# Prompt attention with two heads side by side in the array's columns, long rows first

## The chip, the core and the metric

The kernel runs on one core of a Trainium2 chip. The metric is the device time of one execution in microseconds (us), the median over several runs. Engines: TensorE (PE; its weight loads are listed as PEld), VectorE (DVE), ScalarE (ACT), GpSimd (POOL), SyncE (SP, which issues transfers).

## The reference

One inference step of a two-layer decoder: multi-head latent attention with a gated convolutional feed-forward block, then a state-space layer with another one, for 1024 prompt tokens and 8 x 4 sampled tokens. The change touches the attention of the prompt tokens: 8 heads, 96 channels for queries and keys, 64 for values, causal, all in float32:

```python
def causal_attend(q, k, v, q_pos, k_pos):
    s = jnp.einsum('...qhd,...khd->...hqk', q, k).astype(jnp.float32) * (QK_HEAD ** -0.5)
    mask = k_pos[None, :] <= q_pos[:, None]
    s = jnp.where(mask, s, jnp.finfo(jnp.float32).min)
    p = jax.nn.softmax(s, axis=-1).astype(v.dtype)
    return jnp.einsum('...hqk,...khd->...qhd', p, v)
...
    o = jnp.moveaxis(ob, 0, 1).reshape(b, s, N_HEADS * V_HEAD)
    return o @ w_out, ckv, kpe
```

## The kernel before

The program is a chain of blocks; in each, every engine has its own instruction list, and semaphores order them. `project` makes queries, keys and values: `qT` and `kT` hold 96 channels on the partitions and 1024 tokens in the free dimension per head, `v_all` holds tokens on the partitions. On the way it multiplies queries by the product of both norm gains (`g_qk[:, 2:3]`). `attend_prompt` then attends over the prompt, `attend_cache` over the paged cache for the sampled tokens, and `add_attention` multiplies by the output weights and adds into the residual.

In `attend_prompt` a row is one head's block of 128 queries (index i, from 0 to 7) against its i+1 blocks of 128 keys. Heads follow one another, and the rows of a head go from the shortest to the longest. Row by row:

- TensorE, `score`: queries (copied per head into `q_h` by GpSimd) against keys, up to 512 columns at a time, into one of two score buffers in PSUM.
- VectorE, `row_top`: adds the causal mask to the last block, takes the maximum, multiplies it by minus the scale (line L998).
- ScalarE, `exponentials`: the exponential of scaled scores less the maximum into one of four `probs` buffers, with their sum in `mass`.
- TensorE, `turns`, two rows later: transposes each 128 x 128 block, in groups of up to four, into one of two `turn` buffers in PSUM.
- `keep_probsT`: the groups are copied to `probsT`, in turn by VectorE (L1010) and ScalarE (L1070).
- TensorE, `values`, three rows later: the turned probabilities are the stationary operand (128 columns), the 64 value columns the moving one; the sum over key blocks lies in `out` with queries on the partitions.
- VectorE, `keep_out`: multiplies by the reciprocal of the mass (L1015, L1018) into `o_all`, tokens on the partitions.

A float32 product shows as two records in the trace, a transpose as one. Two heads are written out, the other six run in a loop of two. TensorE also makes `cached_queries` for the next block between the first two rows, and GpSimd, with small pieces on the other engines, prepares the state layer (`prep`) between its copies of queries; ScalarE's piece (`functions`) needs other activation tables.

`add_attention` begins with nine groups of four transposes that bring `o_all` and the sampled tokens' `o_new` to channels on the partitions; ScalarE rounds them (`oT_hi`), VectorE takes the remainder (`oT_lo`), both then split the weights (`w_hi`, `w_lo`), and each output block m is the sum over four k of nine products in reduced precision.

Two other places already use parts of the array's columns: the cached attention's value product (L1378) writes four strips of 32 columns in turn, and the state layer's `state_inputs` (L2809, L2811) two halves of 64 columns, the same `tile_position=(0, 64 * a)` as in the change.

## Time and profile before

| | |
|---|---|
| median of 3 runs | 3085.6 us (3081.18 to 3086.36) |
| profiled execution | 3082.6 us, its span 3080.8 us |
| busy over the span | TensorE 96%, weight loads 90%, VectorE 61%, ScalarE 31%, GpSimd 12% |
| mean granted clock of TensorE | 0.974 |
| prompt attention, first score to last product | 227.06 to 415.80 us |

Spans are from the first to the last instruction; the profiled execution's own time is 1.8 us longer than its span. Busy times count overlapped records once, and the duration of a matmul record is longer than its distance to the next one. The granted clock is 1.00 at 2.4 GHz and 0.50 at 1.2 GHz.

### The profile page before, as it was taken

Reading aid. Unit: us, or ns where it says so; the run is one execution under the profiler, and the core shown is the slowest. Engines: PE = TensorE matmul, PEld = TensorE weight load, DVE = VectorE, ACT = ScalarE, POOL = GpSimd, SP = SyncE. Lnnn points to the kernel's source line nnn. Section 1 sums busy time; section 2 is a strip of 40 time slices with the busy share of each in tenths; the row PEclk is TensorE's granted clock in tenths of the full one; section 3 lists DMA queues with packets and bytes.
Section 4 is the critical chain, followed back from the end, with each engine's and each line's share of the span. In section 5 each row is a group of like instructions: output and inputs, shape, how many; then the busy total and the mean of one; then the engine's idle time right before and its main releaser. Section 6 shows DMA issues by size and latency. Waiting matters only on the chain. (4 is left out here: it accounts for less than half of the span.)

```text
span 3080.8 us, 54233 instructions
## 1 busy us (share of the span) xinstructions
PE 2943.2 (96%) x19232; PEld 2764.0 (90%) x19232; DVE 1890.9 (61%) x3655; ACT 958.4 (31%) x1611; POOL 370.8 (12%) x396
## 2 busy tenths in 40 slices
PE   8979989999998999999999989999989999999998
PEld 5647779989997899999999988989989999999998
DVE  3446767777775566666666666882246566666665
ACT  3434445555553322222222232222122222222221
POOL 1003200000000000000000017650000000000000
PEclk9989999999998999999999998999999999999999
DMA  3010012222221111111111124343111111111111
GB/s 111 28 22 2 35 52 80 75 76 70 75 75 37 41 49 42 52 43 48 41 54 41 34 78 111 81 107 123 49 58 49 42 41 54 41 48 42 53 35 69
DMA packets 262259, 174.34 MB, mean 57 GB/s; under 512 B 77977, under 2 KB 247658, under 8 KB 261818
## 3 DMA queue, kind: packets, MB, share of 16 engines
q1 hardware_dynamic: 261882, 171.85, 19.1%
q8 instruction: 102, 1.67, 0.2%
q14 instruction: 83, 0.68, 0.1%
q10 hardware_dynamic: 192, 0.13, 0.0%
HBM read 149.49 MB, written 22.29 MB: 56 GB/s over the span
## 5 line engine op out<-in xcount | busy, mean ns | idle before, releaser
L1650 PE MATMUL f_up<-h_hi,f_wu_hi 128*128 128x352 f32 x2112 | 460.4, 326 | 16.8 <-DVE h_lo L2164 15.1
L1650 PE MATMUL f_up<-h_hi,f_wu_lo 128*128 128x352 f32 x2112 | 457.5, 324 | 0.0
L1650 PE MATMUL f_up<-h_lo,f_wu_hi 128*128 128x352 f32 x2112 | 457.4, 325 | 0.0
L1650 PEld LDWEIGHTS f_up<-h_hi,f_wu_hi 128*128 128x128 f32 x2112 | 361.6, 190 | 18.0 <-issue 15.7
L1650 PEld LDWEIGHTS f_up<-h_hi,f_wu_lo 128*128 128x128 f32 x2112 | 364.6, 189 | 0.0
L1650 PEld LDWEIGHTS f_up<-h_lo,f_wu_hi 128*128 128x128 f32 x2112 | 361.1, 189 | 0.0
L2077 ACT ACTIVATE f_conv<-f_u_row,f_taps 128x1056 f32<-128x1056 f32 x88 | 111.8, 1270 | 754.5 <-DVE f_u_row L2194 754.5
L2263 DVE TENSOR_TENSOR resid<-resid,f_down 128x352 f32<-128x352 f32 x528 | 271.7, 519 | 110.9 <-PE f_down L2023 107.8
L2023 PE MATMUL f_down<-f_a_hi,f_wd_hi 128*128 (+1 forms) x960 | 318.2, 331 | 6.6 <-DVE resid L2263 5.9
L2023 PE MATMUL f_down<-f_a_hi,f_wd_lo 128*128 (+1 forms) x960 | 310.7, 324 | 0.0
L2023 PE MATMUL f_down<-f_a_lo,f_wd_hi 128*128 (+1 forms) x960 | 310.3, 323 | 0.0
L2194 DVE TENSOR_TENSOR f_u_row<-f_up,inv 128x1056 f32<-128x1056 f32 x88 | 110.6, 1256 | 310.0 <-PE f_up L1650 295.5
L1958 POOL TENSOR_TENSOR f_wd_lo<-raw,f_wd_hi 128x1024 fp32r<-128x1024 f32 x40 | 95.6, 2391 | 1304.9 <-ACT f_wd_hi L2068 1304.9
L2224 DVE SCALAR_TENSOR_TENSOR f_conv<-f_u_row,f_taps,f_conv 128x512 f32<-128x512 f32 x176 | 205.8, 1200 | 11.7 <-issue 2.7
L2023 PEld LDWEIGHTS f_down<-f_a_hi,f_wd_hi 128*128 128x128 f32 x960 | 181.0, 189 | 22.5 <-DVE resid L2263 15.0
L2210 DVE SCALAR_TENSOR_TENSOR f_conv<-f_u_row,f_taps,f_conv 128x512 f32<-128x512 f32 x176 | 129.1, 765 | 106.4 <-ACT f_u_new L2079 106.4
L2023 PEld LDWEIGHTS f_down<-f_a_lo,f_wd_hi 128*128 128x128 f32 x960 | 181.7, 189 | 0.0
L2023 PEld LDWEIGHTS f_down<-f_a_hi,f_wd_lo 128*128 128x128 f32 x960 | 181.2, 189 | 0.0
L1441 ACT ACTIVATE ca_sq<-ca_kn 128x512 f32<-128x512 f32 x256 | 152.0, 594 | 78.5 <-PE ca_kn L1351 78.5
L1554 DVE TENSOR_REDUCE ca_ssum<-ca_sq 128x8 f32<-128x512 f32 x256 | 173.7, 679 | 0.0
L1349 PE MATMUL ca_kn<-ca_wa_hi,ca_cT_hi 128*128 128x256 f32 x512 | 150.1, 307 | 9.5 <-DVE ca_scores L1553 8.9
L1351 PE MATMUL ca_kn<-ca_wb_hi,ca_cT_hi 128*128 128x288 f32 x512 | 141.5, 299 | 0.0
(428 smaller groups left out, 5609.1 us busy)
## 6 DMA issues: line engine op xcount, KB each, us to landing
f_wu<-ffn_w_up SPq DMA_DIRECT2D x86, 512.0 KB, 3.8
ca_cache<-cache_ckv SPq DMA_DIRECT2D x256, 128.0 KB, 2.0
raw<-ffn_w_down SPq DMA_DIRECT2D x44, 512.0 KB, 4.4
raw<-ssm_w_out SPq DMA_DIRECT2D x16, 512.0 KB, 3.9
s_spill<-resid SPq DMA_DIRECT2D x8, 528.0 KB, 10.9
s_u<-sm_ut SPq DMA_DIRECT2D x8, 528.0 KB, 2.7
resid<-s_spill SPq DMA_DIRECT2D x8, 528.0 KB, 8.3
pj_xb<-x_prompt SPq DMA_DIRECT2D x8, 512.0 KB, 3.6
```

What stands on the lines that cost most here:

```text
L1349: nc.tensor.matmul(kn[:, p % 2, 0, 0:HALF], c[:, p // 2 % 2, p % 2, k * P:(k + 1) * P], wa[:, k, :], start=(x == 0 and k == 0), stop=(x == ...
L1351: mm = nc.tensor.matmul(kn[:, p % 2, 1, 0:HALF + QC], c[:, p // 2 % 2, p % 2, k * P:(k + 1) * P], wb[:, s, k, :], start=(x == 0 and k == 0 ...
L1441: nc.scalar.activation(sq[:, p % 2, :].rearrange("p (a c) -> p a c", a=2), kn[:, p % 2, :, 0:HALF], ACT.Square).then_inc(sq_done, 1)
L1554: nc.vector.tensor_reduce(ssum[:, b % 2, p, :], sq[:, p % 2, :].rearrange("p (h d) -> p h d", h=H), AXX, ALU.add).then_inc(ss_done, 1)
L1650: mm = nc.tensor.matmul(out(c), w, x(c), start=(first and n == 0), stop=(last and n == 2))
L1958: nc.gpsimd.tensor_tensor(lo[:, jj, :], wd[:, :], hi[:, jj, :], ALU.subtract).then_inc(wd_lo_done, 1)
L2023: mm = nc.tensor.matmul(down[:, x % 2, 0:CH], w[:, jj, m * P:(m + 1) * P], a[:, chunk(c)], start=(jj == 0 and q == 0), stop=(jj == GJ - 1 ...
L2077: nc.scalar.activation(conv[:, half, :], u_row[:, half, 2:], ACT.Identity, bias=taps[:, 3, bass.ds(t, 1)], scale=taps[:, 2, bass.ds(t, 1)])
L2194: nc.vector.tensor_tensor(u_row[:, half, 2:].rearrange("p (c n) -> p c n", c=NCH), up[:, half, :, 0:CH], inv[:, :].rearrange("p (c n) -> p ...
L2210: nc.vector.scalar_tensor_tensor(out=c[:, own], in0=u_row[:, half, own.start + 1:own.stop + 1], scalar=w[1], in1=c[:, own], op0=ALU.mult, ...
L2224: nc.vector.scalar_tensor_tensor(out=c[:, own], in0=u_row[:, half, own], scalar=w[0], in1=c[:, own], op0=ALU.mult, op1=ALU.add)
L2263: nc.vector.tensor_tensor(cur, cur, down[:, x % 2, 0:CH], ALU.add).then_inc(added, 1)
```

## The change

Heads are taken in pairs, and a step is one row block of both heads; the row blocks of a pair go from the longest to the shortest. `score` reads the queries directly, which `project` has multiplied by minus the scale as well, so that VectorE takes the minimum of masked scores (`row_least`) and the exponential its difference. `values` makes the 64 value columns stationary and the turned probabilities moving; the two heads of a pair write the upper and the lower 64 partitions of `out`, from the left and the right half of the array's columns, in turn. The output has channels on the partitions, so the inverse masses, which lie along the queries' partitions, are spread: VectorE multiplies the identity by them (`set_diagonal`), TensorE multiplies ones by that (`spread`), ScalarE copies the result (`keep_inverse`), VectorE multiplies the output by it (`keep_out`). All copies of turned probabilities are ScalarE's. GpSimd no longer copies queries and runs its preparation in one piece; `functions` stands in ScalarE's step 4, `inverse` in VectorE's step 8. All 32 steps are written out. `add_attention` transposes only `o_new`, and splits output and weights by k in turn. The diff, cut to its core:

```diff
-            nc.gpsimd.tensor_tensor(g_qk[:, 2:3], g_qk[:, 0:1], g_qk[:, 1:2], ALU.mult).then_inc(wq_scaled, 1)
+            nc.gpsimd.tensor_tensor(g_qk[:, 2:3], g_qk[:, 0:1], g_qk[:, 1:2], ALU.mult)
+            pool.drain()
+            nc.gpsimd.tensor_scalar(g_qk[:, 3:4], g_qk[:, 2:3], -SCALE, None, ALU.mult).then_inc(wq_scaled, 1)
...
+                gain = g_qk[:, 2:3] if n == TS else g_qk[:, 3:4]
+                nc.scalar.activation(dst, turn[0:QKH, :, 0:n], ACT.Copy, scale=gain).then_inc(q_kept, 1)
...
+            prep.first_power(pool)
+            prep.discrete(pool)
+            prep.phases(pool)
+            prep.aged_states(pool)
...
+        def rows_at(s):
+            return NQ - 1 - s % NQ
...
+            def values(s):
+                i = rows_at(s)
+                if s == 1:
                     pe.wait_ge(qc_kept, KK)
-                if not isinstance(n, int) or n >= 2:
-                    pe.wait_ge(o_kept, n - 1)
+                if s >= 2:
+                    pe.wait_ge(o_kept, s - 1)
                 for x, (j, m) in enumerate(groups[i]):
-                    pe.wait_ge(pt_kept, h * GT + before[i] + x + 1)
+                    pe.wait_ge(pt_kept, first_group[2 * s + 1] + x + 1)
                     for y in range(m):
-                        mm = nc.tensor.matmul(out[:, i % 2, 0:VH], probsT[:, i % 2, j + y, :],
-                                              v_all[:, j + y, bass.ds(h * VH, VH)],
-                                              start=(j + y == 0), stop=(j + y == i))
+                        for a in range(2):
+                            rows = slice(a * VH, (a + 1) * VH)
+                            h = head_of(2 * s + a)
+                            mm = nc.tensor.matmul(out[rows, s % 2, 0:P], v_all[:, j + y, h * VH:(h + 1) * VH],
+                                                  probsT[:, s % 2, a, j + y, :], start=(j + y == 0), stop=(j + y == i),
+                                                  tile_position=(0, rows.start))
                 mm.then_inc(o_done, 1)
+            def spread(s):
+                pe.wait_ge(diag_done, 2 * s + 2)
+                for a in range(2):
+                    rows = slice(a * VH, (a + 1) * VH)
+                    mm = nc.tensor.matmul(out[rows, s % 2, P:2 * P], ones[:, 0:VH], diag[:, (2 * s + a) % 4, :], start=True, stop=True,
+                                          tile_position=(0, rows.start))
+                mm.then_inc(inv_spread, 1)
...
+            for s in range(STEPS + 2):
+                for a in range(2):
+                    if s < STEPS:
+                        score(2 * s + a)
+                    if s == 0:
+                        cached_queries(a)
+                    if 1 <= s <= STEPS:
+                        turns(2 * s - 2 + a)
+                if s >= 2:
+                    values(s - 2)
+                    spread(s - 2)
...
+                nc.vector.tensor_reduce(least[:, n % 2:n % 2 + 1], scores[:, n % 2, 0:(i + 1) * P], AXX, ALU.min).then_inc(least_done, 1)
+            def inverse_mass(s):
+                dve.wait_ge(p_done, 2 * s + 2)
+                nc.vector.reciprocal(inv[:, s % 2, :], mass[:, s % 2, :]).then_inc(mass_done, 1)
                 dve.drain()
-                nc.vector.tensor_scalar(top[:, i % 2:i % 2 + 1], top[:, 2 + i % 2:3 + i % 2], -SCALE, None, ALU.mult).then_inc(top_done, 1)
-            def keep_probsT(h, i):
-                n = h * NQ + i
-                for x, (j, m) in enumerate(groups[i]):
-                    if (before[i] + x) % 2 == 0:
-                        dve.wait_ge(p_turned, h * GT + before[i] + x + 1)
-                        if x == 0 and (not isinstance(n, int) or n >= 2):
-                            dve.wait_ge(o_done, n - 1)
-                        if not isinstance(h, int) or h * GT + before[i] + x > 0:
-                            dve.wait_ge(pt_kept, h * GT + before[i] + x)
-                        nc.vector.tensor_copy(probsT[:, i % 2, j:j + m, :], turn[:, 0, 0:m, :]).then_inc(pt_kept, 1)
-            def keep_out(h, i):
-                n = h * NQ + i
-                dve.wait_ge(p_done, n + 1)
-                nc.vector.reciprocal(inv[:, i % 4:i % 4 + 1], mass[:, i % 4:i % 4 + 1]).then_inc(mass_done, 1)
-                dve.drain()
-                dve.wait_ge(o_done, n + 1)
-                nc.vector.tensor_scalar(o_all[:, i, bass.ds(h * VH, VH)], out[:, i % 2, 0:VH],
-                                        inv[:, i % 4:i % 4 + 1], None, ALU.mult).then_inc(o_kept, 1)
+            def set_diagonal(n):
+                if n >= 4:
+                    dve.wait_ge(inv_spread, n // 2 - 1)
+                nc.vector.tensor_scalar(diag[:, n % 4, :], ident[:, :], inv[:, n // 2 % 2, n % 2:n % 2 + 1], None, ALU.mult).then_inc(diag_done, 1)
+            def keep_out(s):
+                hp, i = s // NQ, rows_at(s)
+                dve.wait_ge(o_done, s + 1)
+                dve.wait_ge(inv_kept, s + 1)
+                nc.vector.tensor_tensor(oT[:, hp, i * P:(i + 1) * P], out[:, s % 2, 0:P], spread_inv[:, s % 2, :], ALU.mult).then_inc(o_kept, 1)
...
+            for s in range(STEPS + 2):
+                for a in range(2):
+                    if s < STEPS:
+                        row_least(2 * s + a)
+                    if a == 0 and 1 <= s <= STEPS:
+                        inverse_mass(s - 1)
+                    if 1 <= s <= STEPS:
+                        set_diagonal(2 * s - 2 + a)
+                    if s == 0 and a == 1:
                         keep_cached_queries()
-                    if i > 1 or not first:
-                        keep_probsT(*back(h, i, 2))
-                    if i > 2 or not first:
-                        keep_out(*back(h, i, 3))
-            head(0, True)
-            head(1, False)
-            prep.inverse(dve)
-            with dve.Fori(1, H // 2) as hp:
-                head(hp * 2, False)
-                head(hp * 2 + 1, False)
-            keep_probsT(H - 1, NQ - 2)
-            keep_out(H - 1, NQ - 3)
-            keep_probsT(H - 1, NQ - 1)
-            keep_out(H - 1, NQ - 2)
-            keep_out(H - 1, NQ - 1)
+                    if s == NQ and a == 1:
+                        prep.inverse(dve)
+                if s >= 2:
+                    keep_out(s - 2)
...
+                    if s >= 2:
+                        act.wait_ge(o_done, s - 1)
+                    nc.scalar.activation(probsT[:, s % 2, n % 2, j:j + m, :], turn[:, g % 2, 0:m, :], ACT.Copy).then_inc(pt_kept, 1)
+            def keep_inverse(s):
+                act.wait_ge(inv_spread, s + 1)
+                if s >= 2:
+                    act.wait_ge(o_kept, s - 1)
+                nc.scalar.activation(spread_inv[:, s % 2, :], out[:, s % 2, P:2 * P], ACT.Copy).then_inc(inv_kept, 1)
...
+            for s in range(STEPS + 2):
+                for a in range(2):
+                    if 1 <= s <= STEPS:
+                        keep_probsT(2 * s - 2 + a)
+                    if s < STEPS:
+                        exponentials(2 * s + a)
+                if s == NQ // 2:
+                    prep.functions(act)
+                if s >= 2:
+                    keep_inverse(s - 2)
...
+            for k in range(KO):
+                mm = nc.tensor.transpose(turn[:, k, 0:TS], o_new[:, k * P:(k + 1) * P], ident[0:TS, 0:TS])
+            mm.then_inc(turned, 1)
+            pe.wait_ge(lo_done, 1)
             for m in range(KT):
                 if m >= 2:
                     pe.wait_ge(added, m - 1)
                 for k in range(KO):
                     if m == 0:
                         pe.wait_ge(w_low, k + 1)
+                        pe.wait_ge(lo_done, k + 2)
...
             for k in range(KO):
+                nc.scalar.activation(oT_hi[:, k, 0:TP], oT[:, k, :], ACT.Copy).then_inc(hi_done, 1)
                 nc.scalar.activation(w_hi[:, k, :], w[:, k, :], ACT.Copy).then_inc(w_split, 1)
...
             for k in range(KO):
+                dve.wait_ge(hi_done, k + 2)
+                nc.vector.tensor_tensor(oT_lo[:, k, 0:TP], oT[:, k, :], oT_hi[:, k, 0:TP], ALU.subtract).then_inc(lo_done, 1)
                 dve.wait_ge(w_split, k + 1)
                 nc.vector.tensor_tensor(w_lo[:, k, :], w[:, k, :], w_hi[:, k, :], ALU.subtract).then_inc(w_low, 1)
```

## Rows read from the trace of the kernel before

**Rows 1.** Busy us by stretch: one head, 344.0 to 366.2 (span, PE, PEld, DVE, ACT, POOL, clock, DMA).

```profile
344.00:366.20 22.20, 20.69 (x134) 16.00 (x134) 15.62 (x46) 8.53 (x21) 1.04 (x1) 1.00 0.00 0
```

**Rows 2.** Timeline of TensorE from one head's shortest row to the next (start, us).

```profile
341.01 0.44 PE L928 MATMUL pa_scores<-kT,pa_q_h 96*128 x2
...
345.04 1.04 PE L940 MATMUL pa_turn<-ident,pa_probs 128*128 128x128 f32 x8
345.92 1.67 PE L953 MATMUL pa_out<-v_all,pa_probsT 128*128 x14
347.43 0.86 PE L928 MATMUL pa_scores<-kT,pa_q_h 96*128 x2
...
359.71 1.94 PE L928 MATMUL pa_scores<-kT,pa_q_h 96*128 x4
361.48 0.82 PE L940 MATMUL pa_turn<-ident,pa_probs 128*128 128x128 f32 x6
...
363.20 0.44 PE L928 MATMUL pa_scores<-kT,pa_q_h 96*128 x2
```

**Rows 3.** Waits from 278 to 393 us: total, times, longest.

```profile
PE pa_turn L940 <- DVE pa_probsT L1010: 3.6, 5, 0.7
```

**Rows 4.** Timeline of VectorE and ScalarE in the prompt attention.

```profile
228.03 0.29 DVE L996 TENSOR_REDUCE pa_top<-pa_scores 128x1 f32<-128x128 f32 x1
...
349.61 0.58 ACT L1059 ACTIVATE pa_probs<-pa_scores,pa_top 128x384 f32<-128x384 f32 x1 [1.90 <-DVE pa_top L998]
...
358.06 0.59 ACT L1070 ACTIVATE pa_probsT<-pa_turn 128x512 f32<-128x512 f32 x1
...
359.72 0.15 DVE L998 TENSOR_SCALAR pa_top<-pa_top 128x1 f32<-128x1 f32 x1
359.91 1.01 ACT L1059 ACTIVATE pa_probs<-pa_scores,pa_top 128x896 f32<-128x896 f32 x1 [1.27 <-DVE pa_top L998]
...
360.82 0.19 ACT L1059 ACTIVATION_READ_ACCUMULATOR pa_probs<-pa_scores,pa_top 128x1 f32 x1
...
361.68 0.30 DVE L993 TENSOR_TENSOR pa_scores<-pa_scores,pa_mask 128x128 f32<-128x128 f32 x1 [0.45 <-PE pa_scores L928]
...
362.06 1.23 DVE L996 TENSOR_REDUCE pa_top<-pa_scores 128x1 f32<-128x1024 f32 x1
```

**Rows 5.** Timeline of TensorE, cached attention: value product in strips of 32 columns.

```profile
529.16 3.67 PE L1378 MATMUL ca_misc<-ca_cache,ca_shared 128*32 128x257 f32 x64
```

**Rows 6.** State layer: timeline of the two halves of 64 columns, busy times there.

```profile
2020.74 0.44 PE L2809 MATMUL sm_vin<-sm_u,sm_gain_t 128*64 128x128 f32 x4
2020.99 0.26 PE L2811 MATMUL sm_corner<-sm_u,sm_gain_t 128*64 128x8 f32 x4
...
2020.40:2023.20 2.80, 2.80 (x66) 2.78 (x65) 2.03 (x2) 1.83 (x4) 2.66 (x2) 1.00 0.74 128
```

**Rows 7.** Start and end of the prompt attention: timeline, and one stretch's granted clock.

```profile
227.06 0.49 PE L928 MATMUL pa_scores<-kT,pa_q_h 96*128 96x128 f32 x2 [0.69 <-ACT pa_tables L690]
...
230.11 3.62 PE L960 MATMUL pa_out<-qT_s,inv 64*128 64x32 f32 x16
...
252.16 1.28 ACT L699 ACT_TABLE_LOAD   x1
...
231.00:233.00 2.00, 2.00 (x11) 2.00 (x11) 0.17 (x2) 0.56 (x2) 1.23 (x6) 0.50 0.17 16
...
415.52 0.28 DVE L1018 TENSOR_SCALAR o_all<-pa_out,pa_inv 128x64 f32<-128x64 f32 x1 [1.44 <-PE pa_out L953]
```

**Rows 8.** Timeline of the output projection's start.

```profile
976.18 1.94 PE L1736 MATMUL ao_turn<-ident,o_all 128*128 128x128 f32 x8 [1.04 <-PEq L1108]
...
982.86 3.92 ACT L1757 ACTIVATE ao_w_hi<-w_out 128x1024 fp32r<-128x1024 f32 x4
...
983.97 4.63 DVE L1772 TENSOR_TENSOR ao_w_lo<-w_out,ao_w_hi 128x1024 fp32r<-128x1024 f32 x4
...
993.80 0.65 PE L1650 MATMUL ao_acc<-ao_oT_hi,ao_w_hi 128*128 128x352 f32 x3
```

More of the change, by code:

```diff
@@ L878, in attend_prompt @@
         groups = [[(j, min(4, i + 1 - j)) for j in range(0, i + 1, 4)] for i in range(NQ)]
-        before = [sum(len(g) for g in groups[:i]) for i in range(NQ)]
-        GT = sum(len(g) for g in groups)
-        prep = Preparation(nc, sb, sem, consts, EarlyInputs(o_all), scores)
+        def rows_at(s):
+            return NQ - 1 - s % NQ
+        first_group = list(itertools.accumulate([len(groups[rows_at(n // 2)]) for n in range(2 * STEPS)], initial=0))
+        prep = Preparation(nc, sb, sem, consts, EarlyInputs(keep["o_all"]), scores)
         block = ctx.enter_context(nc.Block())
@@ L1025, in keep_cached_queries @@
                                           out[:, 1, k * H * TS:(k + 1) * H * TS].rearrange("p (h b t) -> p b h t", h=H, b=NSEQ)).then_inc(qc_kept, 1)
-            def head(h, first):
-                for i in range(NQ):
-                    row_top(h, i)
-                    if first and i == KK - 1:
-                        keep_cached_queries()
-                    if i > 1 or not first:
-                        keep_probsT(*back(h, i, 2))
-                    if i > 2 or not first:
-                        keep_out(*back(h, i, 3))
@@ L1072, in head, with exponentials @@
-            def head(h, first):
-                for i in range(NQ):
-                    exponentials(h, i)
-                    if i > 1 or not first:
-                        keep_probsT(*back(h, i, 2))
-            prep.keep(act)
-            head(0, True)
-            prep.functions(act)
-            head(1, False)
-            with act.Fori(1, H // 2) as hp:
-                head(hp * 2, False)
-                head(hp * 2 + 1, False)
-            keep_probsT(H - 1, NQ - 2)
-            keep_probsT(H - 1, NQ - 1)
+            def exponentials(n):
+                i = rows_at(n // 2)
+                act.wait_ge(least_done, n + 1)
+                if n >= NPROBS:
+                    act.wait_ge(p_turned, first_group[n - NPROBS + 1])
+                if n >= 4:
+                    act.wait_ge(mass_done, n // 2 - 1)
+                nc.scalar.activation(probs[:, n % NPROBS, 0:(i + 1) * P], scores[:, n % 2, 0:(i + 1) * P], ACT.Exp,
+                                     bias=least[:, n % 2:n % 2 + 1], scale=-1.0, accum_out=mass[:, n // 2 % 2, n % 2:n % 2 + 1]).then_inc(p_done, 1)
@@ L1718, in add_attention @@
         block = ctx.enter_context(nc.Block())
-        def rows(b):
-            return TS if b == NB - 1 else P
         @block.sync
```

146 lines of the change are left out of this document (42 added, 104 removed).

## Prediction

> **What bounds the kernel now.** I read the page first, for the engines' shares of the whole span: TensorE is busy nearly all of it, so a stage counts by what its TensorE waits for or works on. Then the busy times by stretch, to price the stage that the change rewrites. One head of the prompt attention takes 22.20 us, TensorE is busy for 20.69 of them at full clock, VectorE for 15.62, ScalarE for 8.53 [rows 1]. The reader is to see that TensorE sets the pace and that ScalarE has room.
>
> The third view is the timeline of TensorE, where the distance from one start to the next is the price of a piece, since the durations of overlapped matmuls are longer than what they cost. Eight score rows of a head begin at 341.01 and those of the next head at 363.20: 22.2 us. The longest score row (four records of 512 columns) takes 361.48 - 359.71 = 1.77 us, 0.221 per block of 128 keys; eight transposes take 0.88, 0.110 each; fourteen records of the value product take 1.51, 0.108 each, and every block of a row has two of them (0.217) [rows 2]. A head has 36 blocks: 36 x (0.221 + 0.110 + 0.217) = 19.7 us. So 2.5 of the 22.2 us are gaps. The longest entry for TensorE in the list of waits is 3.6 us for VectorE's copies of turned probabilities, in 115 us (0.7 a head) [rows 3]; the rest are shorter waits and the places where one kind of piece follows another, 0.31 a row with all of them.
>
> **What the change does to TensorE.** Scores and transposes stay as they are. The value product is turned round: the values are the stationary operand (64 columns), the probabilities the moving one (128 columns), two heads use the left and the right half of the array. There are as many records as before (two per block and head); what one costs is the question on which the sum hangs. Alone, 128 moving columns cost 0.221 / 2 = 0.110 by the score rows, as much as now; the gain is there only if both halves run at once. No row shows this product, but two show its kind. In the cached attention 64 records of 257 columns, in four strips of 32 columns each, take 3.67 us, 0.057 each; alone each would take 0.222, so four run at once, and entering and leaving the strips costs no more than 3.67 - 64 x 0.0555 = 0.12 [rows 5]. In the state layer the two halves alternate exactly as here, four records of 128 columns and four of 8 columns at a time: 66 records in 2.80 us, 0.042 each, at full clock [rows 6]. One after another the four long ones alone would need 0.44 of the 0.34 that a set of eight takes. Bounds for a long record: 0.055 (two at once, nothing added) and 0.085 (the short ones free). I take 0.06, near the strips.
>
> New on TensorE is the spread of the inverse masses: per step of two rows four records of 128 columns, 4 x 0.06 = 0.24. Entering and leaving the halves I put at 0.2 a step (0 to 0.24 by the strips), the gaps at 0.28 a step (two rows, 0.14 each: a little under half of the 0.31 of now, between 0 and that). In the step that scores row block i, transposes are those of the row before (i+1) and values those of two before (i+2), so TensorE needs 0.442(i+1) + 0.22(i+2) + 0.24(i+3) + 0.72 us; at i = 7 the lagging rows are the short ones of the pair of heads before. From i = 7 down to 0: 4.96, 5.81, 6.83, 5.93, 5.03, 4.13, 3.22, 2.32, in all 38.2.
>
> **VectorE and ScalarE.** VectorE loses its half of the copies of turned probabilities, the scaling of the maximum (0.15 each, row L998) and half the reciprocals; it gains two diagonals and one product a step. ScalarE gains all copies (0.59 for 512 columns, row L1070) and a copy of the spread inverses. A row's exponential takes 0.26 + 0.1075 per block (0.58 at three, 1.01 at seven), the reduction 0.158 + 0.134 per block (0.29 at one, 1.23 at eight), the mask 0.30; from VectorE's end to ScalarE's start lie 0.04 (359.87 to 359.91), and the accumulator's read ends 0.09 after the exponential [rows 4]. The sum over a pair of heads gives ScalarE 13.3 for exponentials with their accumulators, 11.6 for 24 copies of 72 blocks and 2.2 for the inverses (0.27 for 128 columns, an exponential's 0.37 less the 0.1 by which the copy is the shorter at 512): 27.1 of 39, hidden by TensorE.
>
> The order on VectorE makes a loop, though. `keep_out` stands before the next step's `row_least` and waits for `keep_inverse`, which stands on ScalarE behind the step's second exponential. One round: two rows of mask and minimum, 2 x (0.54 + 0.134(i+1)); reciprocal and first diagonal 0.35 (reciprocal as the 0.15 of L998; a diagonal lies between that and the mask's 0.30, I take 0.2); exponential 0.35 + 0.1075(i+1); copy 0.27; product 0.30 as the mask; handovers 0.05 each. Together 2.40 + 0.375(i+1): 5.40, 5.03, 4.65, 4.28, 3.90, 3.53, 3.15, 2.78. A step takes the longer of the two sums: this loop at i = 7 and 0, TensorE between. 5.40 + 5.81 + 6.83 + 5.93 + 5.03 + 4.13 + 3.22 + 2.78 = 39.1 us for a pair of heads, where two heads take 44.4 now; four pairs 156.5.
>
> **Start and end of the stage.** The first score begins at 227.06, the last product of VectorE ends at 415.80: 188.7 us now [rows 7]. After it: 156.5; plus 4.0, since the first step has the cached queries in it (3.62 by their second half, which ran at half clock, so 1.8 for the first, and no lagging work: 9.4 against 5.4) [rows 7]; plus 3.7, since TensorE's clock was granted 0.50 after the first sixteen of these small products and while the others ran [rows 7], and I let 7.5 us of work besides them run at half clock (0 to 7.5 is lost, as it stands with dense rows around); plus 1.5, since two table loads of 1.28 with three small functions fall into ScalarE's step 4 and exceed its slack there; plus 4.0 for the last two half steps (values, spread, copy and product of the shortest rows). In all 169.7: 19.0 us saved. Removing the copies of queries on GpSimd saves nothing, since no wait of TensorE for them is in the list. GpSimd's preparation now runs in one go; its results are due at the end of the stage. The added gain column in the projection is one small GpSimd instruction, bounded by 0.3 us, put at nothing.
>
> **The output projection.** Now 36 transposes, copies and remainders come first, and the weights' split behind them: it begins at 976.18, and the second group of columns at 993.80 [rows 8]. After: four small transposes and their copy (to 977.2), then ScalarE's halves of 0.98 each for output and weights (3.92 for four) and VectorE's of 1.16 (4.63 for four), which paces: first product at 980.5, each further k after 2.32, the fourth at 987.4, its nine matmuls 1.95 at full clock (three rows of 0.65) and 3.9 at half: the second group at 989.4 to 991.3. Saved 4.4 to 2.5, I take 3.2.
>
> **The sum.** 3082.6 - 19.0 - 3.2 = 3060.4 us, made against the profiled execution, which lies 3.0 under the median of the runs; I predict 3060. Under 0.2% (6 us) a measurement of this kernel can't tell from no change.
>
> **The rivals.** (A) The halves run at once, but a weight load of 64 columns for each short product holds them to the upper bound of 0.085. The steps become 42.7, the saving 7.9 in all: 3075. For it: eight loads fill the state layer's 0.34 as well as the columns do; against it: the strips.
>
> (B) The halves don't run at once and each record costs 0.110: 47.0 a pair, 13.2 for start and end, 12.6 us longer, less 3.2: 3092. From 0.105 a record it is slower by 0.2%. Both [rows 5] and [rows 6] speak against it. The Trainium skill would have it so: "TensorE: Matmul & The Clock Gate", Part 3, says that weight loads overlap running matmuls only in another row group, and both heads use all rows. By that rule a load of 64 columns (53 ns there, an estimate) would stand before each record, and nothing would be saved; the strips, which also share all rows, contradict it at 0.057 a record.
>
> (C) The handovers are slower than priced and VectorE's loop paces. With 0.6 more a round the pair takes 40.9, 3067; with 1.2 more 43.7, 3079. Before, the same handovers were covered by other rows; now both heads' rows are equally short at the end of a pair. The Trainium skill, "TensorEngine Tiling (Array Packing)", PSUM Bottleneck, advises both engines for copies out of PSUM once tiles speed TensorE up; here one of them makes all copies. By that rule ScalarE would pace; its 27.1 of 39.1 speak against it.
>
> (D) On the other side: the clock. In the short steps TensorE rests, and after its small products at the start the granted clock stood at 0.50 [rows 7]. If it falls in each pair for the steps i = 2, 1, 0 and 7, their 14.6 us of work become 29.3 against the 15.5 that the steps take: 13.7 a pair, 3115. From 7.1 us a pair it makes the kernel slower. Against it: the granted clock is 1.00 in a head as it is, short rows included [rows 1].
>
> **How the numbers follow.** Chances: the forecast 0.56; better than it 0.10 (0.055 a record, no gaps, no switch, full clock at the start: 36.0 a pair, 153.6 in all, 3043 with 4.4 in the projection); C 0.13; A 0.08; B 0.06; D 0.07. The range 3043 to 3080 takes in the forecast, the better case, C and A, and leaves out B and D. Faster: forecast, better case, most of C and A, 0.82. Same: the rest of those and half of B, 0.08. Slower: D and half of B, 0.10.
>
> **What would show it.** Right: records of the value product 0.06 apart in start, with both halves' loads between them; 39 us from one longest row to that of the next pair; the stage over in about 170 us at clock 1.00; VectorE's row minimum late for `keep_out` only in the shortest rows. Wrong: records 0.085 or 0.11 apart (A, B); TensorE idle before scores for exponentials in many steps (C); clock under 1.00 within the pairs (D). What would make me wrong elsewhere: a stall that the new order brings and I have not followed, such as transposes waiting for ScalarE's copies while it waits for a minimum.

## The result, and the profile after

The changed kernel takes 3041.95 us (median of 4 runs, 3037.04 to 3044.26) against 3085.98 for the kernel before on the same chip: a ratio of 0.9856 [0.9841, 0.9871]. The profiled execution takes 3042.06, 40.5 less than that of before. The direction and the place were right, the size was not: against the profiled execution 22.2 us were forecast, and the time lies 1 us below the range.

The busy times of one pair of heads and of the stretch behind the first cached queries (span, PE, PEld, DVE, ACT, POOL, clock, DMA), which answer to [rows 1] and to the clock of [rows 7]:

```profile
266.00:302.08 36.08, 35.90 (x298) 25.36 (x297) 25.22 (x65) 24.66 (x65) 24.60 (x64) 1.00 0.01 2
230.00:234.00 4.00, 4.00 (x25) 2.72 (x24) 1.78 (x3) 1.20 (x2) 2.18 (x9) 1.00 0.29 28
```

The timeline of the same kernel: the stage's start, one pair of heads with a long value product, VectorE's last product, and the start of the output projection. It answers to [rows 2, 7, 8]:

```profile
226.91 1.99 PE L925 MATMUL pa_scores<-kT,qT 96*128 96x512 f32 x4 [0.69 <-ACT pa_tables L693]
232.63 1.97 PE L970 MATMUL pa_out<-qT_s,inv 64*128 64x32 f32 x16
234.53 1.77 PE L925 MATMUL pa_scores<-kT,qT 96*128 96x512 f32 x4
...
266.04 1.98 PE L925 MATMUL pa_scores<-kT,qT 96*128 96x512 f32 x4
...
280.80 1.97 PE L954 MATMUL pa_out<-pa_probsT,v_all 128*64 128x128 f32 x32
282.60 0.39 PE L964 MATMUL pa_out<-raw,ones 128*64 128x128 f32 x4
282.92 1.35 PE L925 MATMUL pa_scores<-kT,qT 96*128 96x512 f32 x4
...
302.08 1.98 PE L925 MATMUL pa_scores<-kT,qT 96*128 96x512 f32 x4
...
377.49 0.29 DVE L1014 TENSOR_TENSOR o_all<-pa_out,raw 128x128 f32<-128x128 f32 x1 [0.23 <-ACT raw L1062]
...
938.18 0.41 PE L1714 MATMUL ao_turn<-ident,o_new 32*128 32x32 f32 x4 [1.04 <-PEq L1096]
942.34 1.22 PE L1638 MATMUL ao_acc<-ao_oT_hi,ao_w_hi 128*128 128x352 f32 x3 [3.75 <-DVE ao_w_lo L1749]
...
949.11 0.75 PE L1638 MATMUL ao_acc<-ao_oT_hi,ao_w_hi 128*128 128x352 f32 x3 [0.18 <-DVE ao_w_lo L1749]
...
950.67 0.65 PE L1638 MATMUL ao_acc<-ao_oT_hi,ao_w_hi 128*128 128x352 f32 x3
```

The reader is to see three things. A pair takes 302.08 - 266.04 = 36.04 us (two heads took 44.4), and TensorE is busy for 35.9 of them. The 32 records of the value product take 282.60 - 280.80 = 1.80 us, 0.056 each on average, so the halves do run at once: the two records of a block, one in each half, start 0.007 apart, and the next two 0.109 later. The stage runs from 226.91 to 377.78, 150.9 us where it took 188.7: 37.9 saved. The projection's second group of columns begins 12.5 us after its first transposes (17.6 before): 5.1 saved. Of these 43.0 the rest of the kernel gives back 2.5.

In the list of waits of TensorE for that pair (total, times, longest) the wait for copies of [rows 3] is gone; this one line is left:

```profile
PE pa_scores L925 <- ACT pa_probs L1046: 0.2, 1, 0.2
```

### The profile page after: what moved, and what is told of

Its sections match the earlier page's. It is cut to its first block and busy times, and to the rows that moved or that the text cites. A ratio compares the mean times of both kernels' runs of the same rounds, so it can differ in the third digit from the quotient of the medians.

```text
span 3040.3 us, 53822 instructions
## 1 busy us (share of the span) xinstructions
PE 2909.4 (96%) x19328; PEld 2725.2 (90%) x19328; DVE 1857.8 (61%) x3539; ACT 985.6 (32%) x1687; POOL 366.0 (12%) x389
## 5 line engine op out<-in xcount | busy, mean ns | idle before, releaser
L1638 PE MATMUL f_up<-h_hi,f_wu_hi 128*128 128x352 f32 x2112 | 459.7, 326 | 16.8 <-DVE h_lo L2141 15.2
L2000 PEld LDWEIGHTS f_down<-f_a_hi,f_wd_hi 128*128 128x128 f32 x960 | 180.3, 188 | 22.3 <-DVE resid L2240 14.8
L1339 PE MATMUL ca_kn<-ca_wb_lo,ca_cT_hi 128*128 128x288 f32 x512 | 141.6, 299 | 0.0
```

Of the source, the lines that this page charges most:

```text
L1339: mm = nc.tensor.matmul(kn[:, p % 2, 1, 0:HALF + QC], c[:, p // 2 % 2, p % 2, k * P:(k + 1) * P], wb[:, s, k, :], start=(x == 0 and k == 0 ...
L1638: mm = nc.tensor.matmul(out(c), w, x(c), start=(first and n == 0), stop=(last and n == 2))
L2000: mm = nc.tensor.matmul(down[:, x % 2, 0:CH], w[:, jj, m * P:(m + 1) * P], a[:, chunk(c)], start=(jj == 0 and q == 0), stop=(jj == GJ - 1 ...
```

## The experiments

All times in us. "Stage" is from the first score to VectorE's last product in the profiled run, "unit" the distance between two heads (kernels built on before) or two pairs of heads (built on the changed one).

| run | median | before on its chip | ratio [95%] | stage | unit |
|---|---|---|---|---|---|
| before / changed kernel | 3041.95 | 3085.98 | 0.9856 [0.9841, 0.9871] | 188.7 / 150.9 | 22.2 / 36.0 |
| e5 before, loops written out | 3084.24 | 3079.96 | 1.0014 [1.0001, 1.0027] | 190.5 | 22.3 |
| e4 before, ScalarE copies | 3111.52 | 3079.96 | 1.0102 [1.0075, 1.0128] | 221.7 | |
| e6 before, one row later | 3095.30 | 3078.95 | 1.0056 [1.0038, 1.0073] | 198.3 | 22.2 |
| e9 before, ScalarE copies first | 3058.84 | 3080.16 | 0.9934 [0.9911, 0.9956] | 170.0 | 19.9 |
| e11 before, long rows first | 3074.05 | 3080.16 | 0.9977 [0.9955, 0.9999] | 174.0 | 21.0 |
| e12 both of these | 3066.05 | 3082.58 | 0.9938 [0.9917, 0.9958] | 175.6 | 20.2 |
| e10 changed, exponentials first | 3059.83 | 3080.16 | 0.9936 [0.9917, 0.9956] | 183.0 | 42.1 |
| e3 changed, two engines copy | 3065.47 | 3078.95 | 0.9959 [0.9935, 0.9983] | 186.3 | 44.1, 42.4 |
| e1 changed, halves in sequence | 3049.95 | 3079.96 | 0.9900 [0.9872, 0.9929] | 168.6 | 40.9 |
| e8 changed, no spread | 3035.22 | 3078.95 | 0.9861 [0.9828, 0.9894] | 144.0 | 34.7 |
| e7 changed, more on VectorE | 3035.37 | 3078.95 | 0.9871 [0.9837, 0.9905] | 152.1 | 36.3 |
| e2 changed, short rows first | 3044.40 | 3079.96 | 0.9882 [0.9863, 0.9901] | 156.6 | 36.6 |
| e15 changed, again | 3035.30 | 3082.21 | 0.9853 [0.9829, 0.9876] | 150.9 | 36.05 |
| e13 changed, rest filled | 3046.33 | 3082.21 | 0.9893 [0.9871, 0.9915] | 150.9 | |
| e14 before, rest filled | 3082.33 | 3082.21 | 1.0003 [0.9986, 1.0019] | 190.4 | |

### Where before loses 2.4 us a head

The pair is 3 us shorter than forecast, so I went back to the gaps of before. Counted with the prices of the prediction (0.22 a block of scores, 0.11 a transpose, 0.108 a record of values), they lie in four places of a head, 0.94, 0.33, 0.77 and 0.34 us: 2.38 of the 2.5. Two of them in the timeline of before, VectorE's and TensorE's rows:

```profile
339.87 1.22 DVE L996 TENSOR_REDUCE pa_top<-pa_scores 128x1 f32<-128x1024 f32 x1
...
341.43 0.69 DVE L1010 COPY pa_probsT<-pa_turn 128x512 f32<-128x512 f32 x1
...
342.17 1.26 PE L940 MATMUL pa_turn<-ident,pa_probs 128*128 128x128 f32 x7 [0.72 <-DVE pa_probsT L1010]
...
352.42 0.49 PE L940 MATMUL pa_turn<-ident,pa_probs 128*128 128x128 f32 x3
353.52 0.66 PE L953 MATMUL pa_out<-v_all,pa_probsT 128*128 x4 [0.62 <-ACT pa_probsT L1070]
```

The transposes at 342.17 need a turn buffer whose copy stands on VectorE behind the maximum of the longest row; the product at 353.52 needs a copy that stands on ScalarE behind an exponential. Five runs asked what closes these waits.

e5 writes the loops out, to see whether the loop's own instructions make the gaps: they don't.

```diff
-            with pe.Fori(1, H // 2) as hp:
+            for hp in range(1, H // 2):
```

> The kernel before with the loop over heads 2 to 7 of the prompt attention written out, nothing else. Theory 1 (the loop's register instructions run ahead of the engines and cost next to nothing): a head stays at 22.2 us, 3086 us. Rival (they make half or more of the gaps): 20.8 to 21.3 us a head, 3077 us.

e4 gives all copies to ScalarE, which leaves them behind its exponentials.

```diff
-                    if (before[i] + x) % 2 == 1:
-                        act.wait_ge(p_turned, h * GT + before[i] + x + 1)
...
+                    act.wait_ge(p_turned, h * GT + before[i] + x + 1)
```

> The kernel before with one part of the change: ScalarE makes all copies of turned probabilities, VectorE none. Theory 1 (most of the 2.5 us of gaps in a head came from copies that alternate between two engines, each in order behind other work): a head takes 20.3 to 20.8 us instead of 22.2, 11 to 15 us saved in the stage, about 3072 us. Rival (the gaps come with the order of rows or the loop's register work): a head stays at 22.0 to 22.3, 3086 us; if ScalarE then is late for exponentials, longer.

It is 1% slower, and neither guess holds. TensorE's waits between 266 and 374 us in its trace, and TensorE, loads, VectorE, ScalarE and GpSimd in one stretch with the granted clock behind them:

```profile
PE pa_turn L940 <- ACT pa_probsT L1052: 5.9, 5, 1.5
PE pa_out L953 <- ACT pa_probsT L1052: 2.9, 5, 0.7
```

```profile
311.00:327.00 16.00, 16.00 (x62) 12.83 (x61) 4.68 (x17) 3.43 (x10) 12.08 (x34) 0.52 0.01 2
```

The waits moved to the other engine and grew, and after them TensorE ran at half clock. I took this for the end of the theory that the copies make the gaps; it was the end of half of it.

e6 leaves a row more between scores, transposes and values.

```diff
-                    if i > 1 or not first:
-                        turns(*back(h, i, 2))
+                    if i > 2 or not first:
+                        turns(*back(h, i, 3))
```

> The kernel before (3086, loops written out), heads one after another and short rows first as there, but transposes follow three rows behind the scores and values four (two and three there), with eight places for masses and inverses instead of four. Theory 1: the 2.4 us of waits in a head are latency: in the short rows two rows of TensorE's work are shorter than the chain mask, maximum, exponential, transposes, copy; one row more covers most of it, 1.2 to 2.2 us a head, 10 to 18 us in all: 3068 to 3076, and the distance between two heads' first scores falls from 22.2 to 20.0 to 21.0 us. Rival: the waits come of the order of the copies on VectorE and of the four probs buffers, and stay: 22.2 us a head, 3084 to 3088.

The rival holds: 22.17 us a head, again with four gaps of 2.4 us together. Latency isn't it; a copy that stands behind the newest row's maximum is late however old its own row is. The run is slower than before all the same, which neither guess named: its stage is 9.6 us longer, 4.4 of them in the first two heads (51.6 us for 47.2), and most of the rest at the end, where the granted clock was 0.52 from 410 to 425 us.

e9 is e4 with the two pieces on ScalarE exchanged.

```diff
-                    exponentials(h, i)
                     if i > 1 or not first:
                         keep_probsT(*back(h, i, 2))
+                    exponentials(h, i)
```

> The kernel before (3086) with all copies of turned probabilities on ScalarE, as in the earlier run that was 1% slower, but each row's copies now stand ahead of ScalarE's exponential of the newer row, as in the changed kernel; one head at a time, short rows first, value product as before. Theory 1: what closed the 2.4 us of waits in a head is that a copy stands behind nothing that waits for the newest row: not behind a maximum on VectorE (as before), nor behind an exponential on ScalarE (as in the earlier run). Then a head falls from 22.2 to 20.0 to 20.9 us, 10 to 18 us in all: 3068 to 3076. Rival: it takes two rows a step as well; with one row at a time ScalarE's exponential is now held up by the copy, and TensorE waits for it in the short rows: 22 us a head or more, 3084 to 3110.

Its timeline of TensorE at the same two places:

```profile
289.75 0.44 PE L928 MATMUL pa_scores<-kT,pa_q_h 96*128 x2
290.03 0.93 PE L940 MATMUL pa_turn<-ident,pa_probs 128*128 128x128 f32 x7
...
299.94 0.49 PE L940 MATMUL pa_turn<-ident,pa_probs 128*128 128x128 f32 x3
300.27 0.56 PE L953 MATMUL pa_out<-v_all,pa_probsT 128*128 x4
...
309.67 0.44 PE L928 MATMUL pa_scores<-kT,pa_q_h 96*128 x2
```

Transposes 0.28 behind the score row (1.16 before), values 0.33 behind three transposes (1.10 before), the head in 309.67 - 289.75 = 19.92: all four gaps are gone, and the stage is 18.8 us shorter, half of what the whole change saves there. Theory 1 stands, and the time is somewhat below its 3068 to 3076.

e11 reverses the order of rows in before, e12 does both.

```diff
-        groups = [[(j, min(4, i + 1 - j)) for j in range(0, i + 1, 4)] for i in range(NQ)]
+        groups = [[(j, min(4, i + 1 - j)) for j in range(0, i + 1, 4)] for i in reversed(range(NQ))]
```

> The kernel before (3086, loops written out) with the rows of a head from the longest to the shortest, nothing else changed. Theory 1: the order of rows does not close the waits in a head, since the copies keep their places behind maxima on VectorE and exponentials on ScalarE: 21.7 to 22.7 us a head; only the stretch at half clock after the cached queries goes, with the long rows around them: 3 to 6 us less, 3079 to 3084. Rival: the waits came of the short rows at the head's start, whose work is too little cover: 20 to 21 us a head, 3064 to 3074.

> The kernel before (3086) with both of the last changes at once: all copies of turned probabilities on ScalarE, ahead of the newer row's exponential (alone a head fell from 22.2 to 19.9 us, the kernel by 0.66%), and the rows of a head from the longest to the shortest (alone 21.1 us a head, 0.23%); still one head at a time, with the old value product. Theory 1: order and copies close the same waits of TensorE, 2.4 us a head; together a head takes 19.7 to 20.0 us, and the long rows around the cached queries save the 3 to 6 us at half clock besides: 3054 to 3062. What is left to the changed kernel is the two heads side by side, less the spread. Rival: with the longest rows first their maxima and exponentials are late even so, and the head takes 20.5 to 21.3 us: 3064 to 3074.

The order alone closes about half of the gaps (21.0 a head), more than theory 1 allowed and just the rival's edge. With the copies first it adds nothing: 20.22 a head, between theory 1 and the rival, where e9 has 19.92. e12's stage is long since its first rows ran at half clock from the start (below).

### The same parts undone in the changed kernel

e10 puts the exponential ahead of the copies, e3 lets VectorE copy every other group.

```diff
-                    if 1 <= s <= STEPS:
-                        keep_probsT(2 * s - 2 + a)
                     if s < STEPS:
                         exponentials(2 * s + a)
+                    if 1 <= s <= STEPS:
+                        keep_probsT(2 * s - 2 + a)
```

> The changed kernel (3042) with ScalarE's two pieces of a half step exchanged: the exponential of the new row first, then the copies of the old one. Theory 1: the copies must not stand behind the exponential. At the long rows a score row ends, VectorE takes 0.3 + 1.2 and ScalarE 1.1 + 0.2 us, then copies: about 3.4 us after the score row TensorE, which has 2.65 us of work that needs no new turn buffer, waits 0.8 to 2 us in each of the two or three longest half steps: 5 to 10 us a pair of heads, 20 to 40 in the stage, 3062 to 3082, more where the clock falls. Rival: that VectorE copies no more is what counts, the order on ScalarE is indifferent: 3040 to 3046.

> The changed kernel (3042), but VectorE and ScalarE copy the turned probabilities in turn, group by group, as in the kernel before; everything else stays. In the kernel before TensorE waited in four places of a head, 2.4 us in all, and the two that the list of waits names are waits for such copies. Theory 1: the waits came of the copies standing in VectorE's order, so they return here: 1 to 2.4 us a head in part or whole, 8 to 19 us in the stage, 3050 to 3061. Rival: the distance in rows between scores, transposes and values closed them, whoever copies, and VectorE (25.2 of 36.05 us busy in a pair of heads) has room for 12 of the 24 copies of a pair (0.69 for 512 columns): no more than 2 us either way, 3040 to 3044.

TensorE's wait in e10's timeline, behind the second head's score row of 896 columns, and the totals of its waits between 260 and 374 us in e10, between 266 and 374 in e3:

```profile
325.07 1.67 PE L925 MATMUL pa_scores<-kT,qT 96*128 96x512 f32 x4
328.22 1.06 PE L937 MATMUL pa_turn<-ident,pa_probs 128*128 128x128 f32 x8 [1.48 <-ACT pa_probsT L1056]
```

```profile
PE pa_turn L937 <- ACT pa_probsT L1056: 12.2, 11, 1.5
```

```profile
PE pa_turn L937 <- DVE pa_probsT L1021: 8.7, 8, 1.8
...
PE pa_scores L925 <- ACT pa_probs L1061: 4.0, 8, 0.9
```

Either one costs 6.1 to 6.5 us a pair at full clock (e3's pair of 44.1 has a stretch at half clock in it). So two heads a step don't cover a copy that stands behind the newest row. Theory 1 held in both, in e10 within its range (24.5 us over e15 by medians, on two chips), in e3 beyond it, the more so as TensorE began e3's profiled run at half clock. In e3 VectorE's copies stand behind the newest row's minimum, so the run can't tell sharing the copies from their place in the order; copies by VectorE ahead of that minimum were not tried.

### Halves, spread and VectorE's loop

e1 computes all blocks of one head and then those of the other, the same records in the same halves.

```diff
-                for x, (j, m) in enumerate(groups[i]):
+                for a in range(2):
+                    for x, (j, m) in enumerate(groups[i]):
```

> The changed kernel, but each step's value product runs all blocks of the first head and then all of the second, so that consecutive records stay in one half of the array. Theory 1 (the saving in the product is that the two halves run at once, 0.056 us a record): records 0.11 apart again, 144 x 0.054 = 7.8 us longer a pair of heads, the stage 31 us longer, about 3073 us. Rival (the saving comes from the turned-round operands, whose weight loads are 64 columns instead of 128, and not from concurrency): records stay near 0.06, 3042 us.

Timeline of TensorE in e1, the longest value product of a pair:

```profile
324.00 3.00 PE L954 MATMUL pa_out<-pa_probsT,v_all 128*64 128x128 f32 x29
326.74 0.32 PE L964 MATMUL pa_out<-raw,ones 128*64 128x128 f32 x1
326.84 0.27 PE L954 MATMUL pa_out<-pa_probsT,v_all 128*64 128x128 f32 x1
...
327.48 1.35 PE L925 MATMUL pa_scores<-kT,qT 96*128 96x512 f32 x4
```

29 records take 2.74 us, 0.094 each on average instead of 0.056. Inside one head they start 0.109 apart, as theory 1 says, with the same loads of 64 columns, so the rival falls. Where the second head begins, six follow one another 0.05 to 0.06 apart, and records of the spread start between the last values: the halves still overlap at such seams. The gain hangs on records of both halves alternating. Undone in this way it costs 4.9 us a pair; the 7.8 of theory 1 counted no seams.

e8 leaves out the spread (4 records a step and ScalarE's copy), so that its rows are not normalised; e7 adds a reduction of 0.29 us ahead of each diagonal on VectorE.

```diff
-                    spread(s - 2)
...
+                nc.vector.tensor_reduce(more[:, n:n + 1], mask[:, :], AXX, ALU.min)
```

> The changed kernel (3042) without the spread of the inverse masses: its four records a step and ScalarE's copy are left out, the output is multiplied by the identity instead, so that the rows are not normalised. In the changed kernel's trace the spread takes 0.32 us a step with going back to full width. Theory 1: TensorE paces everywhere, so nearly 32 x 0.32 = 10 us go, less the 0.1 that leaving the halves costs anyway: 7 to 10 us, 3032 to 3035, a pair of heads 33.5 to 34.3 us. Rival: without it VectorE's order or ScalarE's paces, and 2 to 5 us of the 10 remain as waits for exponentials: 3037 to 3040.

> The changed kernel (3042) with one more reduction of 128 columns (0.29 us, its result unused) before every diagonal: 0.58 us a step on VectorE, 4.6 a pair of heads. The prediction took the longer of VectorE's loop and TensorE's sum in each step; the pair then was 1.35 us longer than TensorE's sum by its own measured steps, and it was not. Theory 1: TensorE may run ahead of VectorE's loop within a pair, so only the sums over a pair count: 32.7 + 4.6 = 37.3 against 36.05: 1.3 us a pair, 5 in all, 3047. Rival 1: the longer of the two in each step, now with the loop 0.58 longer: 39.5 a pair, 3.4 more, 14 us in all, 3056. Rival 2: the loop does not bind, only VectorE's busy time does (25.2 + 4.6 of 36.05): no change, 3042.

Timelines of TensorE, first e8 at the first steps of a pair, then e7 at the last step of one:

```profile
298.45 1.98 PE L925 MATMUL pa_scores<-kT,qT 96*128 96x512 f32 x4
300.39 1.88 PE L925 MATMUL pa_scores<-kT,qT 96*128 96x512 f32 x4
303.37 1.77 PE L925 MATMUL pa_scores<-kT,qT 96*128 96x512 f32 x4 [0.40 <-ACT pa_probs L1042]
```

```profile
298.88 0.49 PE L926 MATMUL pa_scores<-kT,qT 96*128 96x128 f32 x2
...
301.20 1.98 PE L926 MATMUL pa_scores<-kT,qT 96*128 96x512 f32 x4
```

Without the spread a middle step is 0.22 shorter (5.57 to 5.35 at i = 4), the price of four records at 0.055; the other 0.10 of the 0.32 stays, as the leaving of the halves. The pair gains 1.3 us only, since its first step takes 4.92 as before: the wait for an exponential grows from 0.18 to 0.40 (the rival's point). The stage is 6.9 us shorter, just short of theory 1's 7 to 10; by whole times e8 can't be told from e15.

In e7 the pair grows by 0.24 only, nearly all of it in the last step (301.20 - 298.88 = 2.32 against 2.10). So rival 1, the longer of the two in each step, is out. Rival 2 is nearest: the loop binds in the shortest step and nowhere else that the pair shows. But the run adds less to a round than its 0.58, as VectorE's and ScalarE's rows of the step with the longest rows show:

```profile
307.24 0.27 DVE L1009 TENSOR_REDUCE pa_more<-pa_mask 128x1 f32<-128x128 f32 x1
307.36 1.11 ACT L1048 ACTIVATE pa_probs<-pa_scores,pa_least 128x1024 f32<-128x1024 f32 x1 [1.13 <-DVE pa_least L998]
```

The second reduction runs beside the step's second exponential, which the round waits for anyway. With one reduction a round the loop's sum over a pair is 32.7 + 8 x 0.29 = 35.0 (an estimate), still under TensorE's 36.05. So theory 1's 37.3 was counted too high, and e7 can't tell theory 1 from rival 2. That TensorE runs ahead of the loop and draws on that lead is my reading of it.

### The clock at the start

e2 takes short rows first in the changed kernel.

```diff
-            return NQ - 1 - s % NQ
+            return s % NQ
```

> The changed kernel with each pair's rows from the shortest to the longest. Theory 1 (order matters at the two ends of the stage alone: a longer tail by 5 to 7 us and half clock after the cached queries, 3 us): a pair still takes 36 us, about 3051 us. Rival (the descending order is what closes TensorE's gaps, since each score is covered by the longer lagging rows): gaps of 0.15 to 0.3 us a row return, 38.5 to 41 us a pair, 3061 to 3071 us.

The pair hardly changes (36.6), so the rival falls; the second cached queries take 3.30 us and run into half clock, and the stage is 5.7 us longer, for the 8 to 10 of theory 1. e13 and e14 put six products into TensorE's rest ahead of the stage, e15 is the changed kernel again.

```diff
                     turn_key_weights()
+                    for y in range(6):
+                        nc.tensor.matmul(pkv[:, 0, :], ident[:, :], w_kv[:, 0, 0:512], start=(y == 0), stop=(y == 5))
```

> The changed kernel unchanged, on the chip of the two kernels with the filled rest and for comparison with them; its second profile shows whether the start at clock 1.00 belongs to the kernel or to the execution. Theory 1 (the long rows around the cached queries keep the clock up): a pair of heads at 36.0 to 36.1 us again, the first one at 39.1, clock 1.00 from 228 us on. Rival (chance of the execution): the first pair up to 8 us longer, with a stretch at 0.50.

> The changed kernel (3042) with six products of the identity with 512 columns (0.885 us each by the score rows, 5.3 in all, result unused) ahead of the prompt attention, where TensorE otherwise rests 6.35 us for the sampled tokens' queries, 13 us before the first score row. In most traces here the granted clock is 0.50 after that rest; in the changed kernel's it was 1.00 from the second score row on, in three of the experiments' traces (of other kernels) 0.50 until some 18 us into the stage, which costs 8 us. Theory 1: the half clock at the start comes of that rest; with it filled the clock is 1.00 from the first score row on in every trace, 1 to 2 us less than the changed kernel where that starts well, and no time far above the median. Rival: the clock at the start doesn't hang on that rest (or falls for the small products whatever comes before): no change, or the same stretch at 0.50.

> The kernel before (3086) with the same six products in the same rest. Theory 1: its 10 us at half clock after the cached queries go as well, the second cached queries take 1.97 instead of 3.62 us, and 4 to 6 us are saved: 3079 to 3082. Rival: the small products and the short rows around them bring the clock down by themselves (the rows before them ran at 0.91): no change, 3084 to 3088.

Busy TensorE in two stretches at the start (span, PE, granted clock, DMA) of e15, of e12 and of e14:

```profile
222.00:226.00 4.00, 3.22 (x20) 0.50 0.05 6
...
234.00:238.00 4.00, 4.00 (x25) 1.00 0.00 0
```

```profile
222.00:226.00 4.00, 3.31 (x14) 0.50 0.45 46
...
234.00:238.00 4.00, 4.00 (x13) 0.50 0.00 0
```

```profile
222.00:226.00 4.00, 3.31 (x15) 0.50 0.57 58
...
234.00:238.00 4.00, 4.00 (x10) 0.50 0.00 0
```

In all traces the clock stands at 0.50 some time ahead of the stage. In five of the seven with short rows first (before, e2, e4, e6, e9) it is back at 1.00 shortly before the first score and falls again by 231 us, with the small products and the short rows; from 234 to 238 us all five show 0.50. In seven of the ten with long rows first it is back at the same place and stays at 1.00. In the other five it stayed at 0.50 from ahead of the first score until 13 to 14 us into the stage (e5, e14, short rows first) or 19 to 20 (e3, e10, e12, long rows first). So in these traces the clock stays up with long rows where it has come back, and what decides whether it comes back is open. The rest isn't the cause: filled, it kept the clock at 1.00 until 218 (e13) and 221 us (e14), and then it fell all the same, to 0.57 on the mean of 218 to 222 us in e13 and to 0.50 for 17 us in e14. e14's rival holds. e15 repeats the start of the changed kernel (39.1 and 36.05 us a pair), as its theory 1 says. e13's profiled execution was its fastest (3030.55); its median is 11 us above e15's, its others reached 3051, and no trace here shows where. It is no better version.

## Why the prediction was wrong

**The value product.** Right: the halves run at once, 0.056 a record for 0.06; 0.5 us a pair. Rival B and the rule of the Trainium skill behind it ("TensorE: Matmul & The Clock Gate", Part 3) fall: at 0.056 a record a load of 53 ns doesn't stand in front of each.

**The constant of a step** is the step that failed most, with the start and end close behind it. I put 0.72: spread 0.24, switch 0.2, gaps 0.28. Over the eight steps of a pair what is left beside scores, transposes and values at 0.221, 0.110 and 0.056 is 0.44 to 0.55, and 0.70 in the first with its wait: 4.1 for 5.8, 1.7 a pair. Spread and leaving the halves take 0.32 for 0.44 (by e8 0.22 for 0.24 and 0.10 for 0.2), which is 1.0 of the 1.7; the gaps take 1.6 a pair for 2.2, the other 0.7. So the size of the gaps was not far off, but that was luck, since their cause was wrong: I divided the 2.5 us of a head by its rows and let half of them stay, as if they came wherever one kind of piece follows another. They were four waits for copies, and ScalarE's new order removes them (e9: all of them, with the copies moved to ScalarE and nothing else changed; e10 and e3: such waits come back). I had counted "ScalarE makes all copies" as load only, 27.1 of 39 us, and named a copy behind a row's minimum only as a stall that might come, not as what made the gaps of before. The waits' own rows were there to be asked for: [rows 3] names one place.

**The longer of two sums in each step** added 0.9 a pair that didn't come. VectorE's round was priced about right (its products lie 5.64 to 6.19 apart for 5.40 at i = 7, 2.65 to 2.95 for 2.78 at i = 0), but TensorE's steps were 4.91 and 2.11 there: a loop shorter than TensorE's sum over the pair cost nothing in a step where it was the longer one. e7 rules out the step-by-step sum; how long a lead the buffers hold no run shows. Rival C falls with it, and so does what it drew from the Trainium skill ("TensorEngine Tiling (Array Packing)", PSUM Bottleneck), that ScalarE would pace: its 24.7 of 36.1 us pace nothing. Whether both engines would do better, as the Trainium skill advises there, with copies ahead of the newest row on each, no run here shows; with VectorE's behind it (e3) the kernel was slower.

**Start and end** were put at 13.2 and are 150.9 - 4 x 36.05 = 6.7. The half clock (3.7) didn't come: by the traces above a likely outcome with long rows around the cached queries, seven of ten, and not a sure one. The first pair is 3.1 longer than the next for the 5.5 of first step and functions, the tail 3.6 for 4.0.

**The sum.** Pairs 12.3 below the forecast (6.7 constant, 3.6 longer sums, 2.0 records), start and end 6.5: the 18.8 us between 169.7 and 150.9. The better case's 36.0 a pair is what was measured, but by luck: it left out switch and gaps, which were there, and kept the longer sums, which were not. In the projection the first product and the later k came as priced (4.2 for 4.3 and 10.9 for 11.2 us after its start); the last nine products took 1.56 us for my 1.95 to 3.9, because I used the 0.65 of overlapped records where their distance is 0.49, and let half clock stand that was over. That is the 1.9.

**Where the 37.9 us come from.** Copies on ScalarE and ahead of its exponentials: 18.8 (e9). The two heads side by side with all else that the change has, spread included: 2 x 19.92 - 36.05 = 3.8 a pair, 15.2. The remaining 3.9 lie at the start and the end, where e9 has 10.6 and the changed kernel 6.7. Counted from e12, which has the long rows first as well, order and copies are worth 2 x (22.2 - 20.22) = 4.0 a pair and the rest 2 x 20.22 - 36.05 = 4.4. So about half of the saving in a pair isn't due to the two heads side by side, and which half is the larger depends on the run that one counts from.

## What to carry to other kernels

Before spreading idle time over rows, find each gap in the timeline and ask what stands ahead of its releaser on that engine's list: a copy that frees a buffer for TensorE belongs ahead of work that waits for the newest row. Moving work to an idler engine without its place in the order can cost more than it saves (e4 and e9 differ by 52 us in the stage, much of it by half clock: the granted clock of the stage is 0.83 in e4 and 0.97 in e9). When two engines run in a loop and buffers let one lead, the longer of the two in each step is too much; sums over several steps are the better guess, though no run here measures how far the lead goes.

## What the runs showed of the hardware

Two halves of 64 columns with alternating records cost 0.056 us a float32 record of 128 columns at full clock, on average: they start in pairs 0.109 apart. With one head behind the other it is 0.109 inside a head, 0.094 on average, since records of the two halves still mix at the seam. Leaving the halves costs 0.10 us. The granted clock at the stage's start differs between executions of kernels whose TensorE has the same list there (e11 and e12: 1.00 and 0.50 in the first rows), worth 8.4 us in the first head (23.3 and 31.7). In e12 it stayed at 0.50 for the first 19.6 us of the stage, though TensorE was busy in all of them.
